# Odd mixers: the bias of the v columns added in PSUM by VectorE, rows normalised by ScalarE

### What is the reference?

```python
def odd_mixer(h, w_in, b_in, ln_v_g, ln_v_b, w_s, b_s, w_out):
    z = jax.nn.gelu(h @ w_in + b_in)
    u, v = jnp.split(z, 2, axis=-1)
    v = layernorm(v, ln_v_g, ln_v_b)
    ...
    ws = jnp.where(mask, w_s[:, :t, :t], 0)            # t = 128, lower triangular
    vc = v.reshape(n, n_chunks, t, C_HEADS, C_HEAD_DIM)
    s = jnp.einsum('hts,bnshd->bnthd', ws, vc) + b_s...
    y = (u * s) @ w_out
    return y, v[:, -t:]

for l in range(DEPTH):
    h = modulate(rmsnorm(x, norm_g[l, 0]), sh1, sc1)
    y, ... = even_mixer(...) if l % 2 == 0 else odd_mixer(...)
    x = x + g1 * y
    h = modulate(rmsnorm(x, norm_g[l, 1]), sh2, sc2)
    x = x + g2 * (jnp.square(jax.nn.relu(h @ w_ff1[l])) @ w_ff2[l])
```

### What does the change do?

The matmul of ones by the bias row goes, and with it the rows that held the bias in bf16 (`vbr`, `vb32`) and their preparation. The bias is loaded once for each odd layer, repeated on 128 partitions in f32 (`vbb`), and VectorE adds it to the PSUM bank in place before ScalarE's GELU. The normalised rows are written by ScalarE as Identity(scale * v + shift), in which GpSimd works out the shift, -mean * scale, in a third operation. VectorE's order within a tile changes accordingly: the statistics of group 1 of a tile now follow the addition for group 0 of the next tile.

```diff
--- before.py
+++ after.py
@@ -275,7 +275,9 @@
     tmp_t = [place("tmp%d" % i, (512,), F32) for i in range(2)]
     gat_t = [place("gat%d" % i, (512,), F32) for i in range(3)]
     rs_t = [place("rs%d" % i, (512 if i < 2 else 128,), F32) for i in range(3)]
+    ln_off = top["at"]
     ln_t = [place("ln%d" % i, (512,), F32) for i in range(2)]
+    vbb = place("vbb", (2, 512), F32, ln_off)
     m_off = top["at"]
 
     stk_t = [place("stk%d" % i, (4, 576), BF16, up + i * 4608) for i in range(4)]
@@ -299,10 +301,8 @@
     lnb = place("lnb", (D,), F32, f_off + 14336)
     vnb = place("vnb", (9, D), BF16, up)
     vraw_t.append(place("vraw2", (D,), F32))
-    vbr = place("vbr", (D,), BF16)
     stat = place("stat", (9, 16), F32)
     gadds = place("gadds", (8, 8), F32)
-    vb32 = place("vb32", (D,), F32, m_off)
     assert max(end_even, top["at"]) <= nc.sbuf_usable_end, (end_even, top["at"], nc.sbuf_usable_end)
 
     ps = Ring(sig, "ps", [stack.enter_context(nc.psum_tensor("ps%d" % i, [128, 512], F32)) for i in range(8)])
@@ -614,16 +614,13 @@
                 for g in range(2):
                     if ti == 0:
                         pe.wait_ge(*wfull("ov", b, l, g))
-                        if b == 0 and g == 0:
-                            pe.wait_ge(*at("vbr", o_))
                     wt = wslot("ov", b, l, g)
                     t, full_ = fill("ov", b, l, ti, g, among=MAIN)
                     if g == 0 and ti % 4 == 0:
                         pe.wait_ge(*at("h" if seg < 2 else "hs", b, ni, seg, KC - 1 if seg < 2 else 1))
-                    pe.matmul(t[:, :], onesM[:, :], vbr[:, g * 512:(g + 1) * 512], start=True, stop=False)
                     for k in range(KC):
                         mm = pe.matmul(t[:, :], h[:, k, c0:c0 + 128], wt[:, 4 * k:4 * k + 4, :].rearrange(
-                            "p a b -> p (a b)"), start=False, stop=(k == KC - 1))
+                            "p a b -> p (a b)"), start=(k == 0), stop=(k == KC - 1))
                     mm.then_inc(*full_)
                     behind()
                     if ti == tiles_of(b) - 1:
@@ -921,6 +918,13 @@
                 norms.append(norm(1, 0))
             out_squares(b, l)
 
+        def rows_normed(b, l, ti):
+            out_tile = ti == tiles_of(b) - 1
+            v = vraw.use(b, l, ti, free=("cvout", b, l) if out_tile else ("vnb", b, l, ti))
+            act.wait_ge(*at("vsh", b, l, ti))
+            act.activation(out=vnb[:, ti, :], in_=v[:, :], func=AF.Identity, scale=stat[:, ti, 14:15],
+                           bias=stat[:, ti, 15:16]).then_inc(*inc("vnb", b, l, ti))
+
         def odd(b, l):
             o_ = l // 2
             done = half_done(b, l)
@@ -928,15 +932,16 @@
             for ti in range(tiles_of(b)):
                 t, free = vraw.take(b, l, ti, among=(2,) if ti == tiles_of(b) - 1 else (0, 1))
                 wait(free)
-                if b == 0 and ti == 8:
-                    act.wait_ge(*at("vbr", o_))
                 for g in range(2):
-                    act.wait_ge(*full("ov", b, l, ti, g))
+                    act.wait_ge(*at("vb", b, l, ti, g))
                     bank = ps.use("ov", b, l, ti, g, free=("vg", b, l, ti, g))
                     act.activation(out=t[:, g * 512:(g + 1) * 512], in_=bank[:, :],
                                    func=AF.Gelu_apprx_tanh).then_inc(*inc("vg", b, l, ti, g))
                     if g:
+                        if ti:
+                            rows_normed(b, l, ti - 1)
                         tick(row_ticks(b, ti))
+            rows_normed(b, l, tiles_of(b) - 1)
             if norms and behind["norm"]:
                 next(norms[0], None)
             for g in range(2):
@@ -1324,17 +1329,6 @@
                 norms.append(norm(1, 0))
             out_residual(b, l)
 
-        def prepare_bias(o_):
-
-            dve.wait_ge(*at("vbload", o_))
-            dve.wait_ge(*at("vbr0", o_))
-            dve.tensor_scalar(out=vbr[0:1, :], in0=vb32[0:1, :], scalar1=1024.0, scalar2=None, op0=ALU.mult)
-            dve.tensor_scalar(out=vbr[32:33, :], in0=vb32[32:33, :], scalar1=1024.0, scalar2=None,
-                              op0=ALU.mult).then_inc(*inc("vbhi", o_))
-            dve.wait_ge(*at("vbhi", o_))
-            dve.scalar_tensor_tensor(out=vbr[32:33, :], in0=vb32[32:33, :], scalar=1024.0, in1=vbr[32:33, :],
-                                     op0=ALU.mult, op1=ALU.subtract).then_inc(*inc("vbr", o_))
-
         def prepare_gate(o_, part):
 
             if part == 0:
@@ -1384,27 +1378,32 @@
             dve.bn_stats(out=stat[:, ti, 6 * g:6 * g + 6], in_=v[:, 512 * g:512 * g + 512]).then_inc(
                 *inc("vst", b, l, ti, g))
 
-        def rows_normed(b, l, ti):
-            out_tile = ti == tiles_of(b) - 1
-            v = vraw.use(b, l, ti, free=("cvout", b, l) if out_tile else ("vnb", b, l, ti))
-            st = stat[:, ti, :]
-            dve.wait_ge(*at("vrs", b, l, ti))
-            dve.tensor_scalar(out=vnb[:, ti, :], in0=v[:, :], scalar1=st[:, 12:13], scalar2=st[:, 14:15],
-                              op0=ALU.subtract, op1=ALU.mult).then_inc(*inc("vnb", b, l, ti))
+        def rows_biased(b, l, ti, g):
+            dve.wait_ge(*full("ov", b, l, ti, g))
+            t = ps.tiles[ps.index("ov", b, l, ti, g)]
+            dve.tensor_tensor(out=t[:, :], in0=t[:, :], in1=vbb[:, g, :], op=ALU.add).then_inc(
+                *inc("vb", b, l, ti, g))
+
+        def rows_gathered(b, l, ti):
+            dve.wait_ge(*at("vst", b, l, ti, 1))
+            dve.bn_aggr(out=stat[:, ti, 12:14], in_=stat[:, ti, 0:12]).then_inc(*inc("vvar", b, l, ti))
 
         def odd(b, l):
             o_ = l // 2
             done = half_done(b, l)
             dve.wait_ge(*full(*done))
+            if b == 0:
+                dve.wait_ge(*at("vbbload", o_))
             for ti in range(tiles_of(b)):
+                rows_biased(b, l, ti, 0)
+                if ti:
+                    rows_stats(b, l, ti - 1, 1)
+                    rows_gathered(b, l, ti - 1)
+                rows_biased(b, l, ti, 1)
                 rows_stats(b, l, ti, 0)
-                if ti:
-                    rows_normed(b, l, ti - 1)
-                rows_stats(b, l, ti, 1)
-                dve.wait_ge(*at("vst", b, l, ti, 1))
-                dve.bn_aggr(out=stat[:, ti, 12:14], in_=stat[:, ti, 0:12]).then_inc(*inc("vvar", b, l, ti))
                 tick(row_ticks(b, ti))
-            rows_normed(b, l, tiles_of(b) - 1)
+            rows_stats(b, l, tiles_of(b) - 1, 1)
+            rows_gathered(b, l, tiles_of(b) - 1)
             for g in range(2):
                 for seg in SEGS[b]:
                     o, n = span(seg)
@@ -1478,8 +1477,6 @@
                         ada(*mods_at[8 * a + 4 + g])
                 if late:
                     add_square(*late)
-                if a == 0 and l % 2 == 0 and b == 1:
-                    prepare_bias(l // 2)
             finish(norms)
             norms.append(norm(b, 2 * l + 2, (1,) if (b, l) == (1, DEPTH - 1) else None))
 
@@ -1574,6 +1571,9 @@
                 pool.wait_ge(*at("veps", b, l, ti))
                 pool.tensor_tensor(out=stat[:, ti, 14:15], in0=stat[:, ti, 14:15], in1=mhalf[:, :],
                                    op=ALU.pow).then_inc(*inc("vrs", b, l, ti))
+                pool.wait_ge(*at("vrs", b, l, ti))
+                pool.tensor_scalar(out=stat[:, ti, 15:16], in0=stat[:, ti, 12:13], scalar1=stat[:, ti, 14:15],
+                                   scalar2=-1.0, op0=ALU.mult, op1=ALU.mult).then_inc(*inc("vsh", b, l, ti))
 
         def load_until(*t):
             while nw["n"] <= order[t]:
@@ -1647,7 +1647,6 @@
                 pool.dma_start(out=wsT[:, :, :], in_=wsp_d[o_]).then_inc(*inc("wsload", o_, by=16))
                 pool.dma_start(out=wsTs[:, :, :], in_=wss_d[o_]).then_inc(*inc("wssload", o_, by=16))
                 pool.wait_ge(*at("cbpout", l))
-                pool.memset(vbr[:, :], 0.0).then_inc(*inc("vbr0", o_))
                 load(2)
                 pool.wait_ge(*at("wsload", o_))
                 pool.affine_select(out=wsT[:, :, :], in_=wsT[:, :, :], pattern=[[0, 8], [1, 128]],
@@ -1720,8 +1719,8 @@
                 sp.wait_ge(*at("cbpout", l))
                 sp.dma_start(out=gadd[:, :, :].rearrange("p a b -> p (a b)"),
                              in_=bs_d[o_:o_ + 1].partition_broadcast(128)).then_inc(*inc("bsload", o_, by=16))
-                for q in (0, 32):
-                    sp.dma_start(out=vb32[q:q + 1, :], in_=vb_d[o_:o_ + 1]).then_inc(*inc("vbload", o_, by=16))
+                sp.dma_start(out=vbb[:, :, :].rearrange("p a b -> p (a b)"),
+                             in_=vb_d[o_:o_ + 1].partition_broadcast(128)).then_inc(*inc("vbbload", o_, by=16))
             elif l + 1 < DEPTH:
                 e = (l + 1) // 2
                 sp.wait_ge(*full("out", 1, l, 7, last(1)))
```

### What did one profiled run look like?

One profiled execution on the slowest core, in us unless ns is written; L12 is line 12 of the kernel. 1 busy time (PEld: TensorE's weight loads), 2 busy tenths in 40 slices (PEclk: granted clock), 3 DMA queues, 4 the chain that ended last, 5 costly groups with the idle time before them and its releaser, 6 DMA issues.

```text
span 2961.2 us, 49785 instructions; the slowest of 8 cores (2951.0 to 2961.2 us)
## 1 busy us (share of the span) xinstructions
PE 2850.9 (96%) x17670; PEld 1393.7 (47%) x17670; DVE 1505.1 (51%) x2692; ACT 1015.6 (34%) x1757; POOL 234.3 (8%) x412
## 2 busy tenths in 40 slices
PE   4978999999999999999999999999999999999998
PEld 2443455544444455544444445555444444555443
DVE  2555753452457862453336676234444877334433
ACT  3355441240244450331235445033223446132221
POOL 2201010000010110000011001000000110000000
PEclk9989999999999999999999999999999999999999
DMA  8766467744325367634455446774434343333542
GB/s 175 160 133 141 82 123 133 125 87 84 72 58 104 68 123 129 128 72 78 79 100 99 98 100 111 132 124 82 80 72 86 65 94 72 70 62 82 130 79 86
DMA packets 57609, 294.50 MB, mean 99 GB/s; under 512 B 7572, under 2 KB 20884, under 8 KB 26904
## 3 DMA queue, kind: packets, MB, share of 16 engines
q0 software_dynamic: 38736, 256.89, 47.8%
q1 hardware_dynamic: 18632, 34.42, 4.0%
HBM read 498.34 MB, written 13.24 MB: 173 GB/s over the span
## 4 chain that ended last, share of the span: by engine, by line
PE 82%; DVE 5%; issue 4%; DMA 4%; ACT 3%; SPq 1%; POOL 0%; DVEq 0%; ACTq 0%; POOLq 0%
PE ps L438 74%; PE ps L625 3%; DMA ring<-w_d 3%; PE ps L514 2%; DVE tmp L1059 2%; PE ps L467 1%; DMA stk<-a4b 1%; ACT gat L844 1%; DVE x L1095 1%; PE ps L421 1%; SPq L1527 1%; ACT h L794 0%; PE ps L644 0%; PE ps L623 0%; DVE tmp L1424 0%
## 5 line engine op out<-in xcount | busy, mean ns | idle before, releaser
L438 PE MATMUL ps<-h,ring 128*128 128x512 bf16 (+1 forms) x7232 | 1388.8, 351 | 20.9 <-ACT h L986 5.9
L438 PEld LDWEIGHTS ps<-h,ring 128*128 128x128 bf16 x7232 | 647.9, 98 | 715.2 <-issue 54.8
L438 PE MATMUL ps<-fbuf,ring 128*128 128x512 bf16 (+1 forms) x5120 | 948.5, 347 | 0.6 <-DMA ring<-w_d 0.6
L844 ACT ACTIVATE gat<-ps 128x512 f32<-128x512 f32 (+1 forms) x714 | 375.4, 533 | 1037.4 <-PE ps L438 1008.9
L438 PEld LDWEIGHTS ps<-fbuf,ring 128*128 128x128 bf16 x5120 | 458.5, 98 | 484.5 <-issue 0.7
L1095 DVE SCALAR_TENSOR_TENSOR x<-ps,mods,x 128x512 f32<-128x512 f32 x384 | 288.0, 750 | 679.9 <-PE ps L438 678.8
L1455 DVE TENSOR_TENSOR fbuf<-gat 128x512 bf16<-128x512 f32 (+1 forms) x640 | 386.3, 615 | 441.7 <-ACT gat L844 434.2
L1565 POOL DMA_DIRECT2D ring<-w_d x228 | 123.5, 542 | 2427.7 <-PE ps L438 2284.7
L768 ACT ACTIVATE gat<-x 128x512 f32<-128x512 f32 (+1 forms) x262 | 148.5, 567 | 427.6 <-DVE x L1095 372.1
L438 PE MATMUL ps<-mo,ring 128*128 128x512 bf16 (+1 forms) x1280 | 245.0, 349 | 12.7 <-DVE tmp L1210 4.1
L794 ACT ACTIVATE h<-tmp,mods 128x512 bf16<-128x512 f32 x248 | 176.9, 718 | 87.4 <-DVE tmp L1059 85.3
(11 more groups left out here) (111 smaller groups left out, 1186.5 us busy)
## 6 DMA issues: line engine op xcount, KB each, us to landing
ring<-w_d POOLq DMA_DIRECT2D x228, 1024.0 KB, 9.2
y_d<-x SPq DMA_DIRECT2D x6, 1024.0 KB, 5.0
stk<-a4b SPq DMA_DIRECT2D x32, 135.0 KB, 6.8
stk<-a SPq DMA_DIRECT2D x32, 135.0 KB, 12.1
x<-x_d POOLq DMA_DIRECT2D x2, 2048.0 KB, 28.4
x<-x_d SPq DMA_DIRECT2D x2, 2048.0 KB, 17.7
stk<-a4b POOLq DMA_DIRECT2D x16, 135.0 KB, 5.4
stk<-a POOLq DMA_DIRECT2D x16, 135.0 KB, 8.3
```

Of the source, the lines that this page charges most:

```text
L438: mm = pe.matmul(t[:, 0:n], wt[:, tile * nk + k, :], src[:, k, c0:c0 + n], start=(k == 0), stop=(k == nk - 1))
L844: act.activation(out=t[:, 0:n], in_=bank[:, 0:n], func=func).then_inc(*inc(name, *key))
```

### How fast was the old version?

| | |
|---|---|
| three timed executions | 2969.23, 3402.66, 3466.06 us |
| the profiled execution's own time | 2962.77 us |
| its span, core 1 of 8 (all: 2951.0 to 2961.2) | 2961.2 us |
| PE (TensorE matmul) busy | 2850.9 us, 96% |
| DVE (VectorE) busy | 1505.1 us, 51% |
| ACT (ScalarE) busy | 1015.6 us, 34% |
| POOL (GpSimd) busy | 234.3 us, 8% |
| mean granted TensorE clock of the cores | 0.991 to 0.994 of full speed |
| chain of work that ended last | PE 82%, DVE 5%, issue 4%, DMA 4%, ACT 3% |
| the v loops of layer 1 | about 843 to 882 us and 950 to 985 us of the span |

### What was expected?

TensorE was taken to bound the kernel where the change acts: 14.6 us saved on ones matmuls less 3 us of new stalls, about 12 us below undisturbed executions of 2963 to 2969 us, gave 2954 us, range 2942 to 2969 us.

### Did it help?

Change in run time: +0.35%.

The kernel after took 2979.76 us (median of nine executions; the profiled one 2976.34 us) against 2969.23 us before. The ratio of after to before is 1.0035, with a 95% interval from 1.0022 to 1.0048: it became slower, by about 10 us. On both kernels some executions were disturbed by a lower clock on part of the chip; the medians count them, the ratios leave them out.

A forecast was written before the change was run, and what follows sets the result against it.

The forecast's parts named there:

- the 3 us allowed for new stalls of TensorE: Four v loops: new TensorE stalls were to cost 3 us in all, set against the 14.6 us saved.
- What the ones matmuls cost: v loops of two odd layers: 68 matmuls of 0.21 us, all on the path setting the end, 14.6 us off.
- What each new operation costs: Per v-loop tile: two VectorE additions 1.44 us, ScalarE's pass 1.2 us, GpSimd's third operation about 0.6 us.
- room on VectorE: Nine-tile v loop: VectorE, 0.63 us more a tile, goes from 26.5 of 39 to 32.2 of about 35.1 us.
- The step on waits: v loops: PSUM banks held longer for addition and handover, covered by five banks; 3 us allowed for new TensorE stalls.
- Five banks cover that: v loops: five PSUM banks suffice although each is now held for an addition and its handover as well.
- off the path: v loops: GpSimd's third small operation a tile, about 0.6 us, was not to lie on the path.
- The other side: Nine-tile halves: VectorE and ScalarE wait for each other, backlog reaches gate products; 5 us net more a v loop, 2980 us.

### Why was the prediction wrong?

The prediction was 2954 us, 12 us faster; the kernel became 10 us slower. The main cause is VectorE's time for the additions in PSUM. With each addition cut to 8 of its 512 columns (the other columns' bias left out), all waits and signals kept, the kernel ran at 0.9983 of the time before, against 1.0035 with whole additions; with no addition at all it ran at 0.9969. In the two odd mixers, from the first product of the v columns to VectorE's first square of the MLP behind, that is 420.6 us with the additions, 404.6 us with the short ones and 399.8 us with none; before the change it was 406.7 us.

The term of the sum that was wrong is the 3 us allowed for new stalls of TensorE. With 14.6 us of work gone the mixers grew by 13.9 us, so stalls and what the lower clock behind them costs came to 28.5 us. They were looked for in the four v loops, which did become shorter, from 132.0 to 127.5 us together; the stages behind the loops became 18.4 us longer.

**What the ones matmuls cost.** The prediction put 0.21 us on each of 68, 14.6 us in all. That holds: a group takes 1.73 us without and 1.94 us with one. That all of it lies on the path that sets the end was wrong. With ScalarE normalising and no bias work on VectorE, the mixers took 402.4 us with the ones matmuls and 399.8 us without, only 2.6 us less: TensorE got through the first v loop 3.7 us sooner and then waited 3.14 us for ScalarE's first eviction of u, and behind that pause its clock was lower, which cost 2.9 us more (6.83 us for what takes 3.90 at the full clock; with the ones matmuls the clock did not fall). VectorE's order differs between these two kernels as well, so no run shows the worth of the matmuls alone. In the gate stage behind the loop VectorE is nearly full (before the change 5.69 of the 6 us from 890 us on), so that a TensorE that arrives early stands and waits.

**What each new operation costs.** An addition was priced at 0.72 us and took 0.69; ScalarE's pass was priced at 1.2 us and took 1.24. GpSimd's third operation was priced at 0.6 us and took 0.26 at the median. The two prices that the sums use were right.

**The step that failed: room on VectorE.** The prediction took VectorE's busy time over a window of 39 us for the nine-tile loop, 26.5 us, added the net work and found 32.2 of 35.1, "under TensorE's pace, but narrowly". The window was wider than the loop, which on that core ran from 843.9 to 879.4 us (length; PE, PEld, DVE, ACT, POOL busy):

```profile
843.90:879.40 35.50, 35.50 (x166) 16.10 (x165) 24.43 (x42) 21.43 (x33) 9.15 (x15) 1.00 0.25 60
```

Worked out again from this row, VectorE would need 30.1 of 31.7 us (24.4 and nine times 0.63; 35.5 less 18 times 0.21), and ScalarE 32.6 of 31.7 us (21.4 and nine times 1.24): one had less room than the prediction had it, the other none. This is an estimate; with the ones matmuls and the additions both gone, ScalarE's first eviction of u did come 41.8 us after the loop's first product, 10.5 us after the last one of v had started, against 39.1 and 4.1 us before the change.

An average over the loop hides more. The same loop, cut in two (core 2, first product at 844.9):

```profile
843.00:858.00 15.00, 15.00 (x71) 6.85 (x70) 6.17 (x11) 9.16 (x13) 1.54 (x4) 1.00 0.61 141
858.00:878.00 20.00, 20.00 (x95) 9.02 (x93) 16.31 (x29) 11.52 (x20) 6.49 (x11) 1.00 0.01 1
```

Of the 15 us up to 858 us VectorE was busy for 6.17. ScalarE loads tables there (1.28 us each, three times) and computes the roots of the next norm, and VectorE waits for it; the norm steps come later. ScalarE's and VectorE's timelines of the kernel before:

```profile
849.48 1.28 ACT L777 ACT_TABLE_LOAD   x1
850.77 0.60 ACT L777 ACTIVATE rs<-ps 128x512 f32<-128x512 f32 x1
...
853.31 1.28 ACT L936 ACT_TABLE_LOAD   x1
...
855.31 0.69 DVE L1384 BATCH_NORM_STATS2 stat<-vraw 128x6 f32<-128x512 f32 x1 [4.74 <-ACT vraw L936]
```

From 858 us on it was busy for 16.31 of 20 us, 3.16 us of each 3.88 us tile. With two additions of 0.69 us and without the 0.81 us normalisation that is 3.73 us of work a tile, and TensorE without the ones matmuls wants a tile every 3.46 us. VectorE was over the budget in this stretch before any wait; what the average counted as room was idle time at the loop's start, where the work of the later tiles could not go. By itself this is 0.27 us a tile; the rest of what a tile lost is waits, told below. With the normalisation left on VectorE the work is 4.54 us a tile, VectorE was busy for 18.82 of 20 us, and the kernel took 1.0095 of the time before.

The Trainium skill, "VectorE: DVE Perf Modes", section "The perf-mode tier table", gives fp32 `tensor_scalar` on SBUF twice the rate of fp32 `tensor_tensor`, and `tensor_tensor` with an operand in PSUM the single rate. The trace agrees in kind, with a factor of 1.7: 0.81 us for 1024 columns normalised, 0.79 ns a column, and 0.69 us for 512 added, 1.35 ns a column. VectorE gave away one pass of 0.81 us for two of 0.69 us.

**The step on waits.** "Five banks cover that", with 3 us allowed for new stalls, was wrong as well. A tile took 4.61 us, 0.9 us more than VectorE's 3.73 us of work, as each engine, running its program in order, waits for another: 1.09 us of VectorE for ScalarE's norm step, 0.94 us of ScalarE for the addition, 0.78 us of ScalarE for GpSimd. TensorE wants a tile every 3.46 us, so 0.27 us of the 1.15 us lost is VectorE's work and 0.9 us is waits; the addition's length is in both, and no run parts them. Banks can absorb a late tile, but not a pace that is slower at every tile. Two runs priced the order: the same instructions with VectorE's statistics in their own tile took 5.0 us less in the mixers than the kernel after, and with ScalarE normalising each loop's last rows after two evictions of u they took 6.7 us less. Neither undid the loss; the two were not run together.

The second of these shows the loop's end. After the change, ScalarE's first eviction of u started 48.6 us after the loop's first product, against 39.1 us before. Part of that is the last normalisation, which waited for GpSimd and stood in front of it, although TensorE's first product that reads that tile's rows started at 902.2 us, 12 us after the normalisation had begun: with the last rows later the first eviction started 46.1 us after the first product, 2.5 us sooner. The other 7.0 of the 9.5 us are there without it. The prediction had GpSimd's third operation "off the path"; with the normalisation on ScalarE its result is what ScalarE's queue waits for, 1.17 us at that place. The Trainium skill, "PSUM — Partial Sum Buffer", section "Engine vs sequencer instructions", calls the queues of ScalarE, VectorE and GpSimd strict FIFO. The trace agrees: TensorE's first u products started at 878.16 us and the gate products behind them at 879.89, and ScalarE's eviction of these u columns started only at 891.49, behind the normalisation of 889.74.

**The other side.** The prediction named it: VectorE and ScalarE wait for each other, fall behind and carry the backlog into the gate products, 2980 us. That is what happened, but the forecast was the other case, and that 2980 us stands so close to the measured 2979.76 us is in part luck: it was built on 5 us net for each v loop, the mixers lost 13.9 us over four, 3.5 us each, and four times 5 us on the 2963 to 2969 us that the prediction started from would be 2983 to 2989 us.

**What was not forecast at all.** The normalisation on ScalarE was a gain by itself: with the ones matmuls kept, the kernel ran at 0.9977 of the time before. VectorE loses 0.81 us a tile, ScalarE has the room at a pace of 3.88 us, and the stretch between the two v loops shrank from 73.9 to 70.8 us. Of these 3.1 us, 1.5 us are shorter waits of TensorE for VectorE in the first gate stage (0.73 and 1.92 us before, 1.12 us after the move). Another 1.2 us are the clock: before, the products behind the waits ran in part at 1.2 GHz and took 3.13 us in place of 1.89, and with the normalisation on ScalarE the clock did not fall.

### What carries over to other kernels?

Before an engine is given new work in a loop, cut the loop into stretches and compare the busy time per tile in the fullest one with the pace that the bounding engine will have after the change; idle time at the loop's start is no room. Take the stretch from the loop's own first and last instruction, since a window that is too wide adds room that is not there. A matmul taken from the bounding engine is worth its time only if the stage behind is bound by that engine too, and if the pause that takes its place does not lower that engine's clock. Where each engine runs in order, put work that is needed late behind work that others are waiting for.

### What did the runs show of the hardware?

An addition of 8 columns in place in PSUM took 0.167 us and one of 512 took 0.690 us, so most of the addition's price is its columns, 1.04 ns each, and about 0.16 us is there in any case (an estimate from these two). In half 0 of layer 1, a pause of TensorE of 4.56 us in the kernel after was followed by a lower clock: the granted clock is 0.56 of the full 2.4 GHz, on average, in the stretch that begins with the first product behind the pause, so most of it ran at 1.2 GHz:

```profile
892.00:895.00 3.00, 2.69 (x7) 1.04 (x8) 2.56 (x4) 1.89 (x4) 0.00 (x0) 0.56 1.20 156
```

The pause of 3.14 us in the run without additions had the same sequel, 3.57 us for eight products; behind the pause of 2.14 us in the run with the last rows later, the eight products took 1.89 us. The length of the last pause alone does not settle it: the kernel before has such a stretch too, behind two waits of 0.73 and 1.92 us with small products between them, where the granted clock was 0.55 from 901 to 904 us on core 2:

```profile
901.00:904.00 3.00, 3.00 (x9) 1.12 (x9) 2.54 (x9) 0.73 (x2) 0.00 (x0) 0.55 0.93 178
```

The clock does not explain the loss: there, from the start of the first eight products behind the wait to the start of the next eight, 3.19 us passed before the change (901.14 to 904.33) and 3.63 us after it (892.31 to 895.94), against 1.95 us at the full clock. It does explain part of the gain of the kernel in which only the normalisation moved, which has no such stretch in the odd mixers on any core.
